# Both sides of a head's level operands formed on VectorE

**Profile.** One profiled execution on the slowest core, in us unless ns is written; L12 is line 12 of the kernel. 1 busy time (PEld: TensorE's weight loads), 2 busy tenths in 40 slices (PEclk: granted clock), 3 DMA queues, 4 the chain that ended last, 5 costly groups with the idle time before them and its releaser, 6 DMA issues.

```text
span 854.3 us, 12979 instructions
## 1 busy us (share of the span) xinstructions
PE 812.5 (95%) x5068; PEld 525.6 (62%) x5068; DVE 423.0 (50%) x706; ACT 239.4 (28%) x378; POOL 84.0 (10%) x146
## 2 busy tenths in 40 slices
PE   4999999999999999999999999999999999999892
PEld 2988888999999976576353453534435344352261
DVE  6788888988999993786010201202012021120137
ACT  5656666564454426102102010000100001000011
POOL 1354445530000100000000000000000000000000
PEclk9999999999999999999999999999999999999996
DMA  8422222234444844578999999999999999999991
GB/s 315 171 84 85 83 83 83 107 125 161 148 148 147 320 172 143 229 289 340 425 411 407 429 427 430 424 427 427 428 423 427 427 428 428 428 422 426 429 390 64
DMA packets 33883, 251.16 MB, mean 294 GB/s; under 512 B 4974, under 2 KB 8430, under 8 KB 21674
## 3 DMA queue, kind: packets, MB, share of 16 engines
q1 hardware_dynamic: 31296, 249.18, 71.9%
q10 hardware_dynamic: 2538, 1.32, 0.5%
HBM read 247.99 MB, written 2.48 MB: 293 GB/s over the span
## 4 chain that ended last, share of the span: by engine, by line
PE 57%; DVE 21%; DMA 9%; ACT 9%; issue 2%; ACTq 1%; DVEq 0%; SPq 0%
PE ps L543 56%; DMA ring<-in_w_up_e 8%; DVE ar L1803 5%; DVE ring L1681 4%; DVE split_t L1810 3%; ACT ring L1214 2%; ACT ar L1224 1%; DVE ar L1717 1%; ACT split_w L1133 1%; DVE ar L1728 1%; PE ps L942 1%; DVE ar L1672 1%; ACTq L1263 1%; ACT ar L1186 1%; DMA ring<-in_w_in 1%
## 5 line engine op out<-in xcount | busy, mean ns | idle before, releaser
L543 PE MATMUL ps<-ring,ar 128*64 128x512 f32 (+1 forms) x976 | 202.0, 567 | 1.1 <-DMA ring<-in_w_up_e 1.1
L543 PE MATMUL ps<-ring,xT 128*64 128x512 f32 (+2 forms) x848 | 149.5, 451 | 4.6 <-DMA ring<-in_w_gate_e 3.0
L543 PEld LDWEIGHTS ps<-ring,ar 128*64 128x64 f32 x976 | 68.0, 137 | 120.3 <-issue 112.5
L543 PEld LDWEIGHTS ps<-ring,xT 128*64 128x64 f32 (+1 forms) x848 | 75.2, 153 | 71.7 <-issue 62.7
L543 PE MATMUL ps<-split_x,split_t 128*128 128x320 f32 x672 | 101.0, 310 | 0.5 <-DVE split_t L1810 0.5
L543 PEld LDWEIGHTS ps<-split_x,split_t 128*128 128x128 f32 x672 | 98.6, 188 | 2.5 <-issue 0.8
L2113 DVE TENSOR_TENSOR ar<-ar,ps 128x512 f32<-128x512 f32 (+1 forms) x42 | 28.8, 685 | 134.5 <-PE ps L543 132.7
L543 PE MATMUL ps<-split_x,split_w 128*128 128x320 f32 x480 | 80.7, 324 | 3.3 <-ACT split_x L1165 1.0
L543 PEld LDWEIGHTS ps<-split_x,split_w 128*128 128x128 f32 x480 | 74.1, 196 | 6.5 <-ACT split_x L1168 2.1
L1803 DVE SCALAR_TENSOR_TENSOR ar<-ar,params 128x350 f32<-128x350 f32 x116 | 68.7, 592 | 4.1
L543 PE MATMUL ps<-ar 128*64 128x512 f32 (+7 forms) x424 | 66.7, 342 | 2.9 <-DVE mid L1746 2.9
(11 more groups left out here) (233 smaller groups left out, 860.9 us busy)
## 6 DMA issues: line engine op xcount, KB each, us to landing
ring<-in_w_gate_e SPq DMA_DIRECT2D x29, 2048.0 KB, 21.0
ring<-in_w_up_e SPq DMA_DIRECT2D x29, 2048.0 KB, 17.4
ring<-in_w_down_e SPq DMA_DIRECT2D x22, 2048.0 KB, 17.3
ring<-in_w_in SPq DMA_DIRECT2D x56, 512.0 KB, 4.5
ar<-in_w_down_e SPq DMA_DIRECT2D x4, 1792.0 KB, 18.7
ring<-in_w_down_end SPq DMA_DIRECT2D x3, 2048.0 KB, 35.3
ar<-in_w_up_e SPq DMA_DIRECT2D x3, 1792.0 KB, 14.5
ring<-in_w_o_a SPq DMA_DIRECT2D x8, 512.0 KB, 5.4
```

The source lines that it names most:

```text
L543: return pe.matmul(out, lhsT, rhs, start=start, stop=stop)
```

**Starting point.**

| | before |
|---|---|
| median of three runs | 856.8 us (855.72 to 857.4) |
| span of the profiled execution | 854.3 us |
| TensorE matmul busy | 812.5 us, 95% |
| VectorE busy | 423.0 us, 50% |
| ScalarE busy | 239.4 us, 28% |
| GpSimd busy | 84.0 us, 10% |

**Computes.**

```python
b = jnp.cumsum(logf, axis=2)
diff = b[:, :, :, None, :] - b[:, :, None, :, :]
decay = jnp.exp(jnp.minimum(diff, 0.0)) * causal
attn = jnp.einsum('bhtd,bhsd,bhtsd->bhts', q, k, decay)
o = (jnp.einsum('bhts,bhsv->bhtv', attn, v)
     + jnp.einsum('bhtd,bhdv->bhtv', q * jnp.exp(b), S))
```

**Change tried.** Key and query sides of a level are written by one VectorE instruction each for the subtraction and for the multiplication, 320 elements wide (256 at the first level). For that the negated sums `hnb` are formed and kept in front of `hb`, and the keys `hk` in front of the queries `hq`, so that one access pattern with a fixed step between key and query part reads both: the subtraction takes (-b, b) minus (-anchor, anchor). GpSimd keeps only `level_sums`, and two semaphores between the engines go.

```diff
@@ -198,8 +198,24 @@
         uc = ucf.rearrange("p (b n) -> p b n", b=CT)
         sgu = sgu_f.rearrange("p (b n) -> p b n", b=2)
 
-        (hq, hk, hV, he, hw, hls, hb, heb, hqeb, hkde, hkT, hAM, hAS, hSA, hosq, hrs, hebl, _, hSst, hSo) = carve(
-            0, 2 * T, 2 * T, 384, T, T, T, T, T, T, T, 384, 3 * LW, 384, P, T, T, 4, 892, 2 * P, 2 * P)
+        (hk, hq, hV, he, hw, hls, hnb, hb, heb, hqeb, hkde, hkT, hAM, hAS, hSA, hosq, hrs, hebl, _, hSst, hSo) = carve(
+            0, 2 * T, 2 * T, 384, T, T, T, T, T, T, T, T, 384, 3 * LW, 384, P, T, T, 4, 892 - T, 2 * P, 2 * P)
+        NB_AT = 4 * T + 384 + 3 * T
+
+        def key_query(b, hs, w):
+
+            v = ar[:, b * T:b * T + 2 * (2 * T + hs)].rearrange("p (j t) -> p j t", j=2)[:, :, 0:w]
+            return v.rearrange("p j (m s) -> p m j s", s=2 * hs)[:, :, :, 0:hs]
+
+        def both_sums(hs, w):
+
+            v = ar[:, NB_AT:NB_AT + 2 * (T + hs)].rearrange("p (j t) -> p j t", j=2)[:, :, 0:w]
+            return v.rearrange("p j (m s) -> p m j s", s=2 * hs)[:, :, :, 0:hs]
+
+        def anchors(hs, w):
+
+            v = ar[:, NB_AT:NB_AT + 2 * T].rearrange("p (j t) -> p j t", j=2)[:, :, 0:w]
+            return v.rearrange("p j (m s) -> p m j s", s=2 * hs)[:, :, :, hs - 1:hs].to_broadcast([P, w // (2 * hs), 2, hs])
         two = lambda v: v.rearrange("p (b n) -> p b n", b=2)
         hq, hk, hSst, hSo, hebl = two(hq), two(hk), two(hSst), two(hSo), two(hebl)
         hV, hkT, hAS, hAM = (v.rearrange("p (b n) -> p b n", b=3) for v in (hV, hkT, hAS, hAM))
@@ -265,8 +281,8 @@
         yb_done, mb_ready = sem("yb_done"), sem("mb_ready")
         wh_in = [sem(f"wh_in{b}") for b in range(2)]
         st_in = [sem(f"st_in{b}") for b in range(2)]
-        names = ("f_done q_done v_done ls_ready w_ready k_ready b_ready dr_ready dl_ready E_ready q_sb ac_ready "
-                 "kde_ready xr_ready xk_ready a_done am_ready as_ready qeb_ready kdec_ready kT_done kT_sb s_done sa_sb o_done "
+        names = ("f_done q_done v_done ls_ready w_ready k_ready b_ready dr_ready E_ready q_sb ac_ready "
+                 "kde_ready xr_ready a_done am_ready as_ready qeb_ready kdec_ready kT_done kT_sb s_done sa_sb o_done "
                  "osq_ready rms_done rstd_ready rstd_exp o_out so_ready so_stored hc_dve hp_dve hc_act hp_act hc_pool hp_pool fold_ready v_sb round")
         h = {n: sem(n) for n in names.split()}
         tailT_done, csum_ready = sem("tailT_done"), sem("csum_ready")
@@ -605,7 +621,6 @@
 
                 n1 = 2 * i + b
                 pe.wait_ge(h["xr_ready"], n1 + 1)
-                pe.wait_ge(h["xk_ready"], n1 + 1)
                 if not first:
                     pe.wait_ge(h["am_ready"], 2 * n1)
                     pe.wait_ge(h["ac_ready"], n1)
@@ -1210,7 +1225,6 @@
 
                 n = 2 * i + b
                 act.wait_ge(h["dr_ready"], n + 1)
-                act.wait_ge(h["dl_ready"], n + 1)
                 signal(act, act.activation(X[b], X[b], ACT.Exp), h["E_ready"], n + 1)
 
             def tile_exp(i, b, first):
@@ -1500,37 +1514,7 @@
             pool.wait_ge(wf_in, 16)
             pool.wait_ge(whi_ready, 1)
             signal(pool, pool.tensor_tensor(piece(wl, 0), sh[:, 0, 0].rearrange("p k n -> p (k n)"), piece(whF, 0), ALU.subtract), wlo_ready, 1)
-            cc = Chain(pool, h["hc_pool"], 12)
             pc = Chain(pool, h["hp_pool"], 1)
-
-            def key_decay(i, b):
-
-                n = 2 * i + b
-                cc.turn(n)
-                pool.wait_ge(h["b_ready"], n + 1)
-                for lv, hs in enumerate(LV):
-                    w = SEQ if lv == 0 else T
-                    xv = X[b][:, XO[lv]:XO[lv] + w].rearrange("p (m s) -> p m s", s=2 * hs)[:, :, 0:hs]
-                    bv = hb[:, 0:w].rearrange("p (m s) -> p m s", s=2 * hs)
-                    ins = pool.tensor_tensor(xv, bv[:, :, hs - 1:hs].to_broadcast([P, w // (2 * hs), hs]), bv[:, :, 0:hs], ALU.subtract)
-                    if lv < 6:
-                        cc(ins)
-                signal(pool, ins, h["dl_ready"], n + 1)
-
-            def key_side(i, b):
-
-                n = 2 * i + b
-                pool.wait_ge(h["E_ready"], n + 1)
-                pool.wait_ge(h["k_ready"], n + 1)
-                for lv, hs in enumerate(LV):
-                    w = SEQ if lv == 0 else T
-                    xv = X[b][:, XO[lv]:XO[lv] + w].rearrange("p (m s) -> p m s", s=2 * hs)[:, :, 0:hs]
-                    kv = hk[:, b, 0:w].rearrange("p (m s) -> p m s", s=2 * hs)[:, :, 0:hs]
-                    ins = pool.tensor_tensor(xv, xv, kv, ALU.mult)
-                    if lv < 6:
-                        cc(ins)
-                signal(pool, ins, h["xk_ready"], n + 1)
-                cc.end()
 
             def level_sums(i, b, first):
                 n = 2 * i + b
@@ -1543,32 +1527,21 @@
                 signal(pool, pool.tensor_tensor(hAS[0:BLK, :, 0:BLK], hAM[0:BLK, :, 0:BLK], hAM[0:BLK, :, BLK:2 * BLK], ALU.add), h["as_ready"], 2 * n + 2)
                 pc.end()
 
-            def head_turn(cur, prev, first_prev=False):
-                if cur:
-                    key_decay(*cur)
-                if prev:
-                    level_sums(*prev, first_prev)
-                if cur:
-                    key_side(*cur)
-
-            head_turn((0, 0), None)
-            head_turn((0, 1), (0, 0), True)
+            level_sums(0, 0, True)
             pool.wait_ge(router_in, 32)
             for j, scale in enumerate((g_out, b_out)):
                 pool.tensor_tensor(wgb[:, :, j * NE:j * NE + NE], wrt, scale.rearrange("p (k o) -> p k o", o=1).to_broadcast([P, KT, NE]), ALU.mult)
             with pool.Fori(1, 4) as i:
-                head_turn((i, 0), (i - 1, 1))
-                head_turn((i, 1), (i, 0))
-
-
-            head_turn(None, (3, 1))
+                level_sums(i - 1, 1, False)
+                level_sums(i, 0, False)
+            level_sums(3, 1, False)
 
             pool.wait_ge(tlo_ready, 2 * NG)
             for c in range(1, CT):
                 pool.wait_ge(conv_done, c + 1)
                 ins = pool.tensor_tensor(csum, cT[:, 0, :] if c == 1 else csum, cT[:, c, :], ALU.add)
                 if c < CT - 1:
-                    signal(pool, ins, h["hc_pool"], 12 * HEADS + c)
+                    signal(pool, ins, h["hc_pool"], c)
             ins.then_inc(csum_ready, 1)
 
 
@@ -1654,7 +1627,7 @@
             step(dve.memset(hAS[BLK:P, 0:2, 0:BLK], 0.0))
             step(dve.memset(hAM[BLK:P, 2, :], 0.0))
             signal(dve, dve.memset(hrs, 0.0), h["o_out"], 1)
-            cc = Chain(dve, h["hc_dve"], 15)
+            cc = Chain(dve, h["hc_dve"], 16)
             pc = Chain(dve, h["hp_dve"], 1)
 
             def forget_in(i, b, first):
@@ -1668,30 +1641,29 @@
                 cc(dve.tensor_tensor(hls, hls, hw, ALU.add))
                 if not (first and b == 0):
                     dve.wait_ge(h["kde_ready"], 3 * n)
-                    dve.wait_ge(h["dl_ready"], n)
                 signal(dve, dve.tensor_tensor_scan(hb, reset, hls, 0.0, ALU.mult, ALU.add), h["b_ready"], n + 1)
+                cc(dve.tensor_scalar(hnb, hb, -1.0, None, ALU.mult))
 
             def level_decay(i, b):
 
                 n = 2 * i + b
                 for lv, hs in enumerate(LV):
                     w = SEQ if lv == 0 else T
-                    xv = X[b][:, XO[lv]:XO[lv] + w].rearrange("p (m s) -> p m s", s=2 * hs)
-                    bv = hb[:, 0:w].rearrange("p (m s) -> p m s", s=2 * hs)
-                    ins = dve.tensor_tensor(xv[:, :, hs:2 * hs], bv[:, :, hs:2 * hs], bv[:, :, hs - 1:hs].to_broadcast([P, w // (2 * hs), hs]), ALU.subtract)
+                    xv = X[b][:, XO[lv]:XO[lv] + w].rearrange("p (m j s) -> p m j s", j=2, s=hs)
+                    ins = dve.tensor_tensor(xv, both_sums(hs, w), anchors(hs, w), ALU.subtract)
                     if lv < 6:
                         cc(ins)
                 signal(dve, ins, h["dr_ready"], n + 1)
 
-            def query_side(i, b):
+            def both_sides(i, b):
                 n = 2 * i + b
                 dve.wait_ge(h["E_ready"], n + 1)
                 dve.wait_ge(h["q_sb"], n + 1)
+                dve.wait_ge(h["k_ready"], n + 1)
                 for lv, hs in enumerate(LV):
                     w = SEQ if lv == 0 else T
-                    xv = X[b][:, XO[lv]:XO[lv] + w].rearrange("p (m s) -> p m s", s=2 * hs)[:, :, hs:2 * hs]
-                    qv = hq[:, b, 0:w].rearrange("p (m s) -> p m s", s=2 * hs)[:, :, hs:2 * hs]
-                    ins = dve.tensor_tensor(xv, xv, qv, ALU.mult)
+                    xv = X[b][:, XO[lv]:XO[lv] + w].rearrange("p (m j s) -> p m j s", j=2, s=hs)
+                    ins = dve.tensor_tensor(xv, xv, key_query(b, hs, w), ALU.mult)
                     if lv < 6:
                         cc(ins)
                 signal(dve, ins, h["xr_ready"], n + 1)
@@ -1762,7 +1734,7 @@
                     prev_final(*prev, first_prev)
```

(2 more changed lines are left out.)

**Effect.** The changed kernel takes 862.68 us (median of four runs, 861.88 to 863.53), the kernel before 856.56 us on the same chip (median of four, 855.72 to 857.4). It is 6.1 us slower; the quotient of the two medians is 1.0071.

A forecast was written before the change was run, and what follows sets the result against it. VectorE and ScalarE in alternation were taken to bound the head turns. Terms of +0.65, +0.42 and -0.15 made +0.9 us a turn, about +7 over eight, less 1 to 2: likeliest 862 us, range 854.5 to 868.

The forecast's parts named there:

- What sets the turn: In the eight head turns, about 20 us each, the chain of waits goes round VectorE and ScalarE, hardly through TensorE.
- TensorE would idle longer: In the head turns, TensorE has under 1 us of idle time a turn and was to idle longer.
- The negation: VectorE's added negation of the forget sums in each head turn was to add 0.42 us.
- The wider subtractions: VectorE's seven level subtractions a head turn, 320 elements in place of 160: 4.8 us against 4.15, +0.65.
- undisturbed fold of the masks: VectorE's masking and folding of the previous head was to run undisturbed by GpSimd, -0.15 us a turn.
- The level sums: GpSimd's three sums a turn start with VectorE's subtractions; three collisions were to cost about 1.2 us, as now.
- The strongest way to the other side: GpSimd's sums cost VectorE little, subtractions 3.6 us, negation 0.25: 0.4 us less a turn, 853.5 us; faster by over 0.2%: 0.2.
- The products: VectorE's products shrink from 3.90 to 3.6 us off the chain: no gain, save a little where TensorE waited.
- The sum: The terms of one head turn together were to add 0.9 us, over eight turns about 7 us.
- The first turn: First of eight head turns: with the products it was to take 1 to 2 us off the about +7 us.

**Why the kernel got slower, and the prediction came out.**

The change makes the kernel 6.1 us slower (856.56 to 862.68 us) because it lengthens the work of VectorE that stands between the forget sums and ScalarE's exponential. That stretch is on the chain that paces the eight head turns, and the six turns behind the first grew from 19.80 to 20.66 us in the mean. These six are 5.2 us; in the two profiled executions, which lie 5.8 us apart, the first turn became 0.2 us shorter and the stretch from the last subtractions to the end 0.8 us longer. By parts a turn grew by the negated copy, 0.36 us, and by the wider subtractions, 0.72 us, and got back 0.12 us from the fold of the masks (these add up to 0.96; the rest is taken up below).

The prediction was 862 us. Its steps, one by one:

**What sets the turn.** It said that VectorE and ScalarE pace the turn in alternation. So it was: in the turn read most closely everything from the start of the exponential to the next forget step of VectorE took 10.00 us in both kernels, and what grew was VectorE's stretches before it. ScalarE's wait for the subtractions grew from 4.64 to 5.25 us, and TensorE's wait for the row that VectorE writes after them from 2.9 to 7.3 us in the stretch from 60 to 160 us. The forecast that TensorE would idle longer came out too: in the six turns it idled for 0.7 us a turn before and for 1.4 after. With the subtraction alone put back the time was 856.1 us (0.9998 of before); with the products alone put back it stayed at 863.25 us (862.68 for the whole change). The whole loss is in the subtraction half.

**The negation.** Estimated at 0.42 us, it took 0.33, with its gap 0.36. Moved to ScalarE, it made five of six turns 0.36 us shorter, and the time was 860.63 us; as its interval overlaps that of the changed kernel, the turns and not the time carry this.

**The wider subtractions.** Estimated at +0.65 us, with 0.15 back from an undisturbed fold of the masks. Over the six turns the seven subtractions took 4.77 us in the mean where they took 4.05, +0.72, and the fold 0.76 where it took 0.88. In a turn in which no other instruction disturbed the fold, fold and subtractions together took 5.53 us against 4.94 before, +0.59 (where the old fold had been disturbed, at 1.01 us, the old subtractions were shorter, 3.94, so the sum hardly moved). Undisturbed, 160 elements take 0.34 us (128 at the first level 0.29) and 320 take 0.50, so one instruction for both sides costs less than two, but more than one side alone. The pattern with a fixed step between key and query part is not slow by itself: 320 elements in one stretch took 0.49, and only the last level, with stretches of one element, took 0.58. In sum: seven of the old ones undisturbed would be 0.29 + 6 x 0.34 and six gaps of 0.02, 2.45 us, and seven of the new ones took 3.66 undisturbed, 1.2 us more. What VectorE was spared in return is the collision with GpSimd's work on the key side. Two of the old subtractions show it (chain of waits of the kernel before, start and duration):

```profile
130.14 0.54 DVE ring L1681
...
133.50 0.34 DVE ring L1681
```

The first ran beside GpSimd's subtractions and took 0.54 us, more than 320 elements take undisturbed; the second ran when GpSimd was done. But GpSimd had started 2.9 us earlier, while VectorE masked and folded, and was done 1.3 us after VectorE began, so only the first three of seven VectorE instructions paid. With the level sums taken away the old subtractions took 2.96 us: the key side cost them about 0.5 us. So 1.2 us of added width stand against 0.5 us of collision spared, +0.7 us without the level sums (3.66 against 2.96) and +0.59 with them, fold included.

**The level sums.** The prediction held that they would go on colliding, at about 1.2 us a turn "as now". That is right in both kernels: with the sums reduced to one element the subtractions fell from 4.74 to 3.66 us in the changed kernel and from 4.15 to 2.96 in the old one, the turn by 1.03 us in each. So these collisions are no part of the loss, although they are dear: without the sums the changed kernel took 854.46 us, 8.2 less, and the old one 849.94, 6.6 less. The old one could not use all of it, as TensorE was then busy without a gap: its turn fell by 1.03 us where its subtractions fell by 1.19. The strongest way to the other side, 853.5 us, stood on these sums costing VectorE little; they did not cost little. In one turn of the old kernel a subtraction began inside each of the three sums (of 0.99, 0.45 and 0.58 us; the last two from the timeline, the last subtraction from the chain of waits):

```profile
132.17 0.45 POOL L1542 TENSOR_TENSOR ar<-ar 64x128 f32<-64x128 f32 x1
132.70 0.58 POOL L1543 TENSOR_TENSOR ar<-ar 64x192 f32<-64x192 f32 x1
```

```profile
132.84 0.64 DVE ring L1681
```

The three subtractions took 1.05, 0.51 and 0.64 us in place of 0.34, and each ended 0.20 us after its sum. In the changed kernel the three that began inside a sum ended about 0.36 us after it. The Trainium skill, in "SBUF — State Buffer", section "Who interferes with whom", says that a VectorE instruction with two SBUF inputs contends with a GpSimd one that reads SBUF, and that the shared ports are an exclusive lock. The trace agrees that every subtraction outlasts the sum that it met. A wait in full would put its end 0.34 us behind the sum in the old kernel and 0.50 in the new one; by the measured 0.20 and 0.36, some 0.14 us of each (an estimate from these differences) ran beside the sum all the same.

**The products.** They became 0.24 us shorter (3.90 to 3.66) and GpSimd was freed of them. The prediction allowed them a small gain where TensorE waits for them. None shows: with the wide products as the only change the kernel took 856.1 us against 856.3 before (ratio 0.9989 to 1.0008). They run beside about 10 us of ScalarE work and end early enough either way. This small term missed.

**The sum.** +0.9 us a turn was forecast, from +0.65, +0.42 and -0.15; measured were +0.72, +0.36 and -0.12, which is +0.96, and a turn that grew by 0.86. Two misses of opposite sign thus cancelled in part, and so a part of the close agreement is luck. The 0.1 us between 0.96 and 0.86 lies in one of the six turns, which grew by 0.37 us only (the others by 0.84 to 1.12): the gap in which ScalarE issues two transfers of the state was 1.57 us there where it had been 1.81, and the fold saved 0.25. The first turn was forecast to add little, and it added nothing: 17.27 us, 17.45 before.

**What to carry to other kernels.**

Before work moves from GpSimd to VectorE, find out how much of the two really ran side by side: an engine that had started early and was nearly done cost the other little, and taking over its share costs the full extra elements. Price a wider instruction by the difference of two measured widths (0.34 to 0.50 us here), and add every helper that the merged form needs, such as a negated copy, when it stands on the chain. What still collides afterwards is a term of its own, and only a run with it taken away, in both kernels, tells to which of them it belongs.

**What the runs showed of the hardware.**

When the level sums were taken from the kernel before, TensorE was busy without a gap (two windows of about a turn each: length, then the busy time and instructions of TensorE, its weight loads, VectorE, ScalarE and GpSimd, TensorE's granted clock, the DMA share and GB/s):

```profile
85.00:104.00 19.00, 19.00 (x193) 17.83 (x192) 15.97 (x30) 12.52 (x23) 8.16 (x18) 1.00 0.27 93
104.00:123.00 19.00, 19.00 (x193) 17.82 (x192) 16.35 (x30) 12.72 (x24) 8.22 (x18) 1.00 0.26 93
```

Its turn was 18.77 us in the mean, against 19.80 with the sums. At about 18.8 us TensorE thus takes over as the limit, so no more than about 1 us a turn was to be had from VectorE at all.

In the turn from 124 to 144 us of the kernel before, ScalarE also computes nothing for 1.22 us while it issues two transfers of the state, and this gap stands on the chain of waits that sets the turn. In the same turn of the changed kernel it is 1.22 us as well.

When the changed kernel ran with its negation on ScalarE, one turn of the profiled execution took 20.99 us where the other five took 20.27. The granted clock fell to its lower level, 1.2 GHz, in it (windows with the same columns; a clock of 1.00 is 2.4 GHz):

```profile
116.00:118.00 2.00, 0.48 (x4) 0.51 (x5) 1.70 (x3) 1.57 (x1) 0.00 (x0) 1.00 0.00 0
118.00:120.00 2.00, 2.00 (x13) 1.87 (x13) 1.67 (x5) 1.87 (x5) 0.00 (x0) 0.80 0.00 0
120.00:122.00 2.00, 2.00 (x9) 2.00 (x8) 1.86 (x5) 1.91 (x4) 0.00 (x0) 0.50 0.43 100
122.00:124.00 2.00, 2.00 (x13) 2.00 (x13) 1.64 (x4) 0.45 (x2) 0.00 (x0) 0.84 0.97 367
```

TensorE had been idle for 1.61 us and had then run again for about 1.7 us when it fell. Its 24 products of the next projection then took 5.32 us; in the changed kernel the same 24 took 3.78, though TensorE had been idle for 1.99 us before them and its clock stayed at 2.4 GHz. Why it fell in one and not in the other stays open.
